# Choosing the second tile of experts in the stage that follows, in a two-layer decoder step on one core

## The diff under test

Units 1 and 2 (the second and third) leave out the choice of their second tile at the end of their stages. It runs in the next window, from 0.25 to 0.37 of its steps, as a thread that ends in a stage `turn_index`, put in between the mixers' stages. In windows 1 and 2 the four-phase order takes the place of the five-phase one. In window 0 the thread ends at 0.44 instead of 0.465. Unit 3 is chosen as before.

```diff
             if k == 0:
                 s = sample_batch(0)
                 phases = [[all_of("u", s)], [all_of("u", a), all_of("v", s, 0.3, 0.6)], [all_of("v", a)], [all_of("u", b)], [all_of("v", b)]]
+            if k in (1, 2):
+                phases = [[all_of("u", a)], [all_of("v", a)], [all_of("u", b)], [all_of("v", b)]]
             if k < 3:
                 own = None
                 if k == 2:
                     own = Room()
                     own.u, own.m, own.normed = samples[1], rooms[1][0], None
                 first = [paced(LP.after_experts(Walked.batches), 1)] if k > 0 else []
-                stages, meanwhile = first + LP.token_mixers(units[k + 1], prompt_room(units[k + 1]), own), []
-                if k == 0:
-                    stages.insert(DELTA_CHUNKS + 1, paced(LP.turn_index(u, 1), 2))
-                    meanwhile = [spread(LM.choose_tile(u, None, 1, True), LP, LP.walked, 0.29, 0.465)]
+                stages, meanwhile = first + LP.token_mixers(units[k + 1], prompt_room(units[k + 1]), own)[:None if k == 2 else -1], []
+                stages.insert(DELTA_CHUNKS + len(first) + (k == 2), paced(LP.turn_index(u, 1), 2))
+                meanwhile = [spread(LM.choose_tile(u, None, 1, True), LP, LP.walked, *([0.29, 0.44] if k == 0 else [0.25, 0.37]))]
                 expert_windows.append(window(stages, [], phases, *meanwhile))
```

## The program it belongs to

```python
q = (x @ wq).reshape(n, 8, 2, 64)
s = jnp.einsum('nhpk,hpek->nhpe', q, sub_keys)            # 8 heads, 2 x 128 keys
s1, i1 = lax.top_k(s[:, :, 0], 16)
s2, i2 = lax.top_k(s[:, :, 1], 16)
cand_s = s1[..., :, None] + s2[..., None, :]               # 256 candidates a head
cand_i = i1[..., :, None] * 128 + i2[..., None, :]
top_s, pick = lax.top_k(cand_s.reshape(n, 8, 256), 16)
idx, gate = take_along_axis(cand_i, pick), softmax(top_s)  # 128 experts a token
act = gelu(einsum('nd,ned->ne', x, u_tab[idx]))
y = einsum('ne,ned->nd', gate * act, v_tab[idx])           # x = x + gate2(c) * y
```

## The kernel as it stood

| | |
|---|---|
| time, median of 3 runs | 4137.72 us (4126.3 to 4140.68) |
| profiled execution | time 4137.48 us, span 4135.6 us |
| GpSimd gathers | 2112, 2139.7 us busy (1086.6 + 1053.1) |
| VectorE busy | 2508.2 us (61%) |
| TensorE busy | 2376.9 us (57%) |
| DMA share from slice 7 of the 40 on | 90 to 99% |
| moved | 1372.43 MB, mean 332 GB/s |

### Its profile

How to read it: one execution, slowest core, us unless ns; L and a number is a source line. 1 busy time by engine, 2 the same in 40 slices (tenths; PEclk the granted TensorE clock), 3 DMA queues, 4 the chain that set the end, 5 groups by cost and what they waited for, 6 DMA issues and landing times. The chain is left out here.

```text
span 4135.6 us, 41962 instructions
## 1 busy us (share of the span) xinstructions
PE 2376.9 (57%) x12302; PEld 1332.1 (32%) x12302; DVE 2508.2 (61%) x5506; ACT 659.6 (16%) x1773; POOL 2286.7 (55%) x2244
## 2 busy tenths in 40 slices
PE   5836778384676474657765539585565134432364
PEld 2523636062335231543443127243331111100120
DVE  1383544677748967693496767717938784457612
ACT  1114111111330111013111011241120100000100
POOL 0174000367676567466765764766557655655575
PEclk7967887586687787777877769797876556665675
DMA  6654145899999999999999999999999989999998
GB/s 255 210 182 137 49 166 191 272 342 325 342 374 358 401 382 404 378 361 382 404 378 400 405 354 392 375 364 370 369 344 387 351 323 337 397 369 406 397 387 254
DMA packets 503181, 1372.43 MB, mean 332 GB/s; under 512 B 67530, under 2 KB 210291, under 8 KB 495612
## 3 DMA queue, kind: packets, MB, share of 16 engines
q0 software_dynamic: 306176, 1107.44, 70.0%
q1 hardware_dynamic: 178348, 245.52, 16.9%
q10 hardware_dynamic: 18432, 16.79, 1.2%
HBM read 1357.79 MB, written 11.95 MB: 331 GB/s over the span
## 5 line engine op out<-in xcount | busy, mean ns | idle before, releaser
L2605 POOL DMA_INDIRECT arena<-in_peer_u_dram,arena x1056 | 1086.6, 1029 | 1032.3 <-DVE arena L2661 438.4
L2605 POOL DMA_INDIRECT arena<-in_peer_v_dram,arena x1056 | 1053.1, 997 | 542.3 <-issue 273.9
L2661 DVE CUSTOM_DVE_ANT_0 arena<-arena,banks 128x1024 f32<-128x1024 f32 x809 | 946.7, 1216 | 66.4 <-DMA arena<-in_peer_u_dram,arena 59.2
L2771 PE MATMUL banks<-arena 128*32 128x512 f32 x4096 | 672.6, 788 | 436.0 <-DMA arena<-in_peer_v_dram,arena 380.2
L2771 PEld LDWEIGHTS banks<-arena 128*32 128x32 f32 x4096 | 144.7, 129 | 866.5 <-issue 862.3
L2661 DVE CUSTOM_DVE_ANT_0 arena<-arena 128x1024 f32<-128x1024 f32 (+1 forms) x247 | 293.1, 1222 | 185.8 <-DMA arena<-in_peer_u_dram,arena 180.1
L842 PE MATMUL banks<-arena 128*128 128x256 f32 (+1 forms) x1024 | 248.5, 405 | 17.3 <-PEq L832 17.3
L842 PEld LDWEIGHTS banks<-arena 128*128 128x128 f32 x1024 | 206.0, 204 | 62.3 <-issue 30.3
L2256 POOL DMA_INDIRECT arena<-in_cache_sb_k_dram,arena x64 | 84.0, 1312 | 211.4 <-POOLq L2249 179.8
L836 PE MATMUL banks<-arena 128*128 128x264 f32 (+1 forms) x768 | 184.4, 402 | 24.6 <-PEq L832 24.6
L836 PEld LDWEIGHTS banks<-arena 128*128 128x128 f32 x768 | 152.1, 200 | 60.9 <-issue 36.2
(11 more groups left out here) (368 smaller groups left out, 3756.0 us busy)
## 6 DMA issues: line engine op xcount, KB each, us to landing
arena<-in_w_in_dram SPq DMA_DIRECT2D x52, 1024.0 KB, 16.6
arena<-in_w_ada_dram SPq DMA_DIRECT2D x48, 1024.0 KB, 7.8
arena<-in_w_out_dram SPq DMA_DIRECT2D x24, 1024.0 KB, 11.8
arena<-in_peer_wq_dram SPq DMA_DIRECT2D x24, 1024.0 KB, 16.5
arena<-in_peer_u_dram,arena POOLq DMA_INDIRECT x1056, 7.9
arena<-in_peer_v_dram,arena POOLq DMA_INDIRECT x1056, 7.0
arena<-in_cache_sb_k_dram SPq DMA_DIRECT2D x128, 128.0 KB
arena<-in_cache_sb_v_dram SPq DMA_DIRECT2D x128, 128.0 KB
```

What stands on the lines that cost most here:

```text
L2605: pool_.indirect_dma_start(G_[g % GR][0:b.parts, :], None, tables[0 if which == "u" else 1], bass.IndirectOffsetOnAxis(ap=rows_of, axis=0) ...
L2661: vec.tensor_tensor_reduce(row, row, h, 1.0, 0.0, ALU.mult, ALU.add, b.AV[0:b.parts, n:n + 1]).then_inc(freed_by_dve, 1)
L2771: last = pe_.matmul(ps[6 + i][j * QUAD:(j + 1) * QUAD, :], DR[:, r % NDR, j, :], G_[b.of_row[4 * r + j] % GR][:, i * GBLK:(i + 1) * GBLK], ...
```

## A guess before measuring

Transfers were taken to set the pace through the expert windows. From 4138 us, 18 us of gain came off and 8 us were added (handover and late first-tile choice, 2 us each in two windows): about 4128 us, range 4098 to 4156.

## Measured

The edit cost 1.2% of the run time.

The changed kernel takes 4186.0 us, median of 4 runs (4179.52 to 4198.29), against 4133.43 us for the kernel before (4126.3 to 4140.68): a ratio of 1.0123, 95% interval 1.0101 to 1.0145. It is slower by 53 us.

What follows compares the result with a forecast made beforehand.

Steps and rivals of the forecast that it cites:

- The rate at an occupied DMA: Expert windows: transfers set the pace at DMA share 0.99 to 1.02; only the rate, 388 to 414 GB/s, is left to win.
- Put where VectorE has some 80 us of 100 free, and fits: Moved choice, in its new place in the next window: one choice should take 40 to 65 us of VectorE, and fits.
- The size of the choice: VectorE: two choices in the 100 us from 2250 on took 76 us, so one should take 40 to 65.
- The gain of 18 us from less VectorE work between the dots: Windows 0 and 1: other stages spread out, a tenth less other VectorE work between dots; 12 us won in window 1, half in 0.
- the 6 us won there: Window 0: half of the 12 us gain taken for window 1, from less other VectorE work between the dots.
- GpSimd's wait for VectorE's dots: Window 1: GpSimd waited 117 us for VectorE to give buffers back; a tenth, 12 us, taken as won.
- The handover from dots of a to sums of a without dots between: Two windows: no dots between to cover gelu, gate and turn; charged 2 us each.
- The rival, the first tile's choice too late at the window ends: Ends of windows 0 and 1: 12 buffers run dry, about 17.5 us each, nothing won, about 4165 us; slower overall had 0.23.

## Looking back

### Why the prediction was wrong

Forecast were 4128 us and, more likely than not, no loss; 4186.0 us was measured, 1.0123 of before (1.0101 to 1.0145), outside the range of 4098 to 4156.

**The main cause.** Window k is the stretch in which the experts of unit k run beside the mixers of the next unit. The choice of a tile's experts, some 55 us of VectorE (526 us busy in window 1 with it, 471 without), was moved from a place where nothing waited for it, the end of a window, into the sums of tile a in the window after, where mixer stages on TensorE wait for VectorE and ScalarE. TensorE takes its work in a fixed order, so such a stage holds up the sums behind it, the sums hold the 12 gather buffers, and the transfers starve.

In window 2 this is shown. Pieces of the choice stood in front of the norms of keys and queries (12.8 us) and of window attention, the stage after them; TensorE waited 13.5 us for the norms, 10.0 of them at once, and 11.4 us in window attention, with sums behind. Over the 10.0 us GpSimd stood 9.6 us without a free buffer, and the DMA engines then fell to 108 GB/s for 8 us. With the thread of that window alone moved past both stages these waits were 6.3 and 1.2 us, window 2 shrank from 833.3 to 812.9 us with the same 103 us of VectorE work in the phase, and the kernel took 4166.3 us.

In window 1 the thread is shown to cost, and the way in part. With window 1 as well relieved of its thread (and its old order of phases and unit 1's old choice back) the kernel took 4147.7 us, and window 1 shrank from 790.3 to 766.5. In the profiled executions all five versions with a thread in window 1 took 786 to 794 us for that window, and the three without took 766 to 771, one of these with the new order of phases. The sums of tile a account for 10 of the 24 us. The two steps together give back 38 of the 53 us.

The Trainium skill, "PSUM — Partial Sum Buffer", section "Engine vs sequencer instructions", says that the queues of VectorE are strict FIFO and that matmuls start and complete in program order. By that rule a wait of one stage is a wait of all that stands behind it, and the trace agrees: 32 matmuls of sums follow the 10.0 us wait back to back.

**The rate at an occupied DMA: read rightly, and the wrong thing made of it.** The prediction took from the kernel before that the choices ran under the best rate, 414 GB/s, and concluded that taking them away from there costs nothing. That holds: with a choice less, window 1 took 766.5 against 768.0 us. By the same numbers there was nothing to gain there either.

**"Put where VectorE has some 80 us of 100 free, and fits": this step failed.** The 80 us were a sum over 100 us; they lay between short pieces of work for which TensorE waits. The prediction priced the choice by room and gave its position in the order no price at all. That term was 0 and measured about 20 us in each of two windows. The size of the choice, put at 40 to 65 us and measured at 55, was right by luck: the 76 us that it was taken from, in the 100 us from 2250 on, were not two choices but one and part of the next, which began at 2328.8 us.

**The gain of 18 us from less VectorE work between the dots: made in part, and given back.** Window 0 was 12 to 16 us ahead of the kernel before early in the sums of tile b, in three executions (and 4 in one whose window 0 was unchanged, so part of it is spread). The stages, spread over the whole window, came later, and the output projection and queries fell under the sums of b, which cost 18.6 us in window 0 and 17.5 in window 1. An idle stage at the end of both windows took these two losses away and the earlier gains with them: 4178.1 us against 4186.0, with windows 0 and 1 as long as without it. The prediction counted the first half of this exchange alone; window 0 took 844.5 to 849.2 us in the three executions against 843.8 before, so the 6 us won there did not come. GpSimd's wait for VectorE's dots in window 1, of which a tenth was to be won, went from 116.7 to 116.5 us.

**The handover from dots of a to sums of a without dots between, 2 us each.** With the order of phases alone the kernel took 4145.1 us, 1.0028 of before (1.0006 to 1.0049), some 10 us by medians in place of 4, which the interval does not exclude. Window 1 took 770.5 us against 768.0; window 2 could not be read, as the one trace was of an execution 19 us above that kernel's median.

**The rival, the first tile's choice too late at the window ends, with 12 buffers running dry: it didn't happen.** GpSimd's waits for the choice came to 0.3 us in windows 1 and 2 each, and the last 32 gathers before each of these window ends lost nothing on the kernel before.

What stays open: the last 10 to 15 us of the 53, between the changed order of phases and a late thread in window 2; where 14 of the 24 us of window 1 went; and why a later but narrower thread there saved nothing (4180.5 us with both threads moved, 14 us above the thread of window 2 alone moved). No version was faster than the kernel before.

### What to carry to other kernels

Free time of an engine is room only if no other engine waits in order for what comes next on it; before work is moved into a gap, ask which instructions follow it there, who waits for them, and what stands behind that waiter. Work that already runs under a transfer-bound stretch with nothing waiting for it gains nothing by a move, however full it makes the engine. And where a fixed schedule is spread over a window, taking a piece out moves every other stage: price where each of them lands.

### What was not expected of the hardware

The share of time in which the DMA engines are occupied hardly tells what they move: at shares of 0.98 and more the rate ran from 372 GB/s (sums of a in window 2, late thread) to 414 (sums of b before the change). The Trainium skill, "Perfetto Trace Analysis", section "Identifying the Most-Contended Engine", says to judge DMA by memory utilization, as occupancy of 16 engines misleads. The traces agree; window 1 as a whole in the windows view, before:

```profile
1625.00:2393.00 768.00, 458.78 (x2417) 274.44 (x2417) 527.06 (x1225) 129.72 (x373) 505.83 (x513) 0.78 0.99 387
```

and after:

```profile
1631.00:2420.00 789.00, 470.79 (x2417) 282.82 (x2409) 525.83 (x1225) 128.09 (x372) 496.70 (x512) 0.78 0.98 376
```

The share gave up one hundredth, the rate and the window 3%. The two rows also hold the case in short: the same 526 to 527 us of VectorE, in another order.
